# Gated linear attention: projections by seven products of half blocks, level factors made in place by doubling

**Profiler page.** The page is one execution under the profiler, slowest core; times in us unless marked ns, Lnnn a source line. Parts: engine busy times, 40 slices in busy tenths (PEclk is TensorE's granted clock), DMA queues, the critical chain, the costliest instruction groups (busy, mean ns, idle before and its releaser), DMA issues.

```text
span 3685.4 us, 54608 instructions
## 1 busy us (share of the span) xinstructions
PE 3558.8 (97%) x22490; PEld 2351.3 (64%) x22490; DVE 1982.4 (54%) x3490; ACT 1276.6 (35%) x2385; POOL 1027.1 (28%) x1008
## 2 busy tenths in 40 slices
PE   8999999999999999999999999999999999999998
PEld 4555555665668876676676657444455544878887
DVE  3544453355445335777777764344677742454543
ACT  3443443222231114444444441675445431011000
POOL 2212121222210004666666660122454430000000
PEclk9999999999999999999999999999999999999999
DMA  5121111011112121101111011121010111312221
GB/s 222 63 78 69 49 63 52 35 35 46 35 57 81 69 108 47 47 25 47 47 47 47 30 47 66 55 101 71 33 47 19 44 58 60 114 69 92 85 79 55
DMA packets 27255, 229.82 MB, mean 62 GB/s; under 512 B 2816, under 2 KB 6528, under 8 KB 9472
## 3 DMA queue, kind: packets, MB, share of 16 engines
q1 hardware_dynamic: 27008, 226.33, 16.5%
HBM read 224.22 MB, written 2.10 MB: 61 GB/s over the span
## 4 chain that ended last, share of the span: by engine, by line
PE 87%; DVE 6%; ACT 3%; issue 2%; POOL 1%; DMA 1%; SPq 0%; DVEq 0%; POOLq 0%; ACTq 0%
PE bank L1212 12%; PE bank L1505 9%; PE bank L1431 7%; PE bank L1849 7%; PE bank L1515 5%; PE bank L1876 4%; PE bank L1628 3%; PE bank L1495 3%; PE bank L1587 2%; PE bank L1767 2%; PE bank L1337 2%; PE bank L1594 2%; PE bank L1370 2%; PE bank L1159 2%; PE bank L1813 2%
## 5 line engine op out<-in xcount | busy, mean ns | idle before, releaser
L1505 PE MATMUL bank<-hT,ring 128*128 128x256 f32 (+1 forms) x1024 | 349.8, 490 | 0.0
L1212 PE MATMUL bank<-xT,ring 128*128 128x384 f32 x896 | 323.4, 494 | 2.2 <-ACT Y L1991 2.1
L1505 PEld LDWEIGHTS bank<-hT,ring 128*128 128x128 f32 x1024 | 189.6, 190 | 122.0 <-issue 108.1
L3488 POOL TENSOR_TENSOR ring<-ring 128x512 f32<-128x512 f32 x112 | 146.4, 1325 | 428.8 <-DMA ring<-in_w 427.1
L1212 PE MATMUL bank<-hT,ring 128*128 128x384 f32 x672 | 244.2, 495 | 0.1
L1212 PEld LDWEIGHTS bank<-xT,ring 128*128 128x128 f32 x896 | 161.2, 190 | 108.0 <-issue 15.4
L1628 PE MATMUL bank<-hT,ring 128*128 128x512 f32 x384 | 178.8, 599 | 4.8 <-ACT Y L1966 4.8
L1515 PE MATMUL bank<-ring,hT 128*128 128x128 f32 x1536 | 182.0, 277 | 0.0
L1515 PEld LDWEIGHTS bank<-ring,hT 128*128 128x128 f32 x1536 | 176.3, 192 | 2.1
L1212 PEld LDWEIGHTS bank<-hT,ring 128*128 128x128 f32 x672 | 122.1, 191 | 81.8 <-issue 17.4
L3651 POOL TENSOR_TENSOR hT<-hT,arena 128x512 f32<-128x512 f32 x3 | 5.1, 1724 | 558.6 <-ACT arena L1903 558.6
(11 more groups left out here) (589 smaller groups left out, 7705.3 us busy)
## 6 DMA issues: line engine op xcount, KB each, us to landing
ring<-in_w SPq DMA_DIRECT2D x51, 2048.0 KB, 8.4
ring<-in_w SPq DMA_DIRECT2D x45, 1024.0 KB, 4.8
ring<-in_w SPq DMA_DIRECT2D x20, 1280.0 KB, 5.5
ring<-in_w SPq DMA_DIRECT2D x10, 1536.0 KB, 7.4
ring<-in_w SPq DMA_DIRECT2D x8, 1408.0 KB, 5.9
ring<-in_w SPq DMA_DIRECT2D x6, 512.0 KB, 3.4
xT<-in_xT SPq DMA_DIRECT2D x1, 3072.0 KB, 14.6
xT<-in_xT SPq DMA_DIRECT2D x4, 512.0 KB, 7.5
```

The source lines that it names most:

```text
L1212: ins = e.matmul(bank[spot["st", kind, n, at]][:, 0:384], left[:, k], right[:, k], start=first and k == 0, stop=k == 3, skip_group_check=True)
L1505: ins = e.matmul(m[:, 0:b - a], w[:, k, sl(1 + d)], hT[:, k, a:b], start=k == 0, stop=k == 7)
L3488: e.tensor_tensor(s[:, i], l, r, op).then_inc(up("st_s", (kind, n, i)), 1)
```

**Timings so far.**

| what | value |
|---|---|
| time, median of 3 runs (lowest to highest) | 3687.05 us (3684.85 to 3688.73) |
| time of the profiled execution | 3687.2 us |
| its span, first to last instruction | 3685.4 us |
| TensorE matmuls busy over the span | 3558.8 us (97%) |
| VectorE, ScalarE, GpSimd busy over the span | 1982.4 us (54%), 1276.6 us (35%), 1027.1 us (28%) |
| mean granted TensorE clock | 0.994 of full speed |

**Computes.**

```python
def project(h):
    q, f_fwd, f_bwd, i, z = _split_cols(h @ w_in, C_SIZES)

    def decay(f_pre):
        f = lb + (1.0 - lb) * jax.nn.sigmoid(f_pre.astype(F32))
        return _bht(_heads(1.0 - f, HG_HEADS)), _bht(_heads(jnp.log(f), HG_HEADS))

    rec = (_bht(_heads(jax.nn.silu(q), HG_HEADS)), _bht(_heads(i, HG_HEADS)), (decay(f_fwd), decay(f_bwd)))
    return rec, z
...
# one chunk of one direction; lf is the log of the decay, and both directions are summed
b = jnp.cumsum(lfc, axis=2)
o = jnp.einsum('bhtk,bhkv->bhtv', qc * jnp.exp(b), S)
pair = jnp.exp(jnp.where(tri, b[:, :, :, None, :] - b[:, :, None, :, :], -jnp.inf))
a = jnp.einsum('bhtk,bhtsk->bhts', qc, pair * kc[:, :, None, :, :])
o = o + jnp.einsum('bhts,bhsv->bhtv', a, vc)
bL = b[:, :, -1:, :]
S = jnp.exp(bL[:, :, 0])[..., None] * S + jnp.einsum('bhsk,bhsv->bhkv', kc * jnp.exp(bL - b), vc)
```

**Modification.** The two forget projections of a head form one block product: half of the features and half of the tokens on one side, the forward and the backward gate on the other. It is made with seven products of half blocks (four blocks of 128 features by 384 tokens) where eight would be the plain count. The values of two heads are made the same way, with tokens as rows. The sums of weight halves are made by GpSimd (four of 512 elements per partition for each product), the differences of the activations once by VectorE (four of 1536 elements) in the stage ahead, and the seven results are drained by ScalarE and VectorE into the outputs. The weights come in slabs of 1 MB: forget gates per head, queries and values per pair of heads.

The level factors are products of decays now. They begin as the decayed queries and the keys of both directions, levels run from width 1 to 64, and each level is made in place from the one before by multiplying half of the blocks by the total decay of the neighbouring block; the totals are doubled in width as well. The states, which used exponentials of their own, use the factors after the last level. The seven exponentials of a head's levels, the logarithm of the decay and its cumulative sum are gone; a copy by ScalarE that packs the keys is there for widths under 32, and a cumulative product for the 256 context tokens. The order of work is a list of chunks with fixed times (1.29, 1.39, 1.72 us) into which eleven ticks of a head are placed.

```diff
-        made += [("zc_s", p + 1)] * (p < 6) + [("zcp", p)]
+        made += [("zc_s", p + 1)] * (p < 6) + [("zcp", p)] + [("gs_t", p - 2)] * (2 <= p < 6)
...
-def gl_project(j):
-    made = [[("gl_q", j, c)] for c in range(4)]
-    late = [[("gl_qd", j)]]
-    for d in range(2):
-        f = [[("gl_f", j, d, 0, c)] for c in range(4)] + [[("gl_f", j, d, 1, c)] for c in range(2)]
-        for group in f:
-            made.append((late.pop(0) if late else []) + group)
-        late = [[], [("gl_g", j, d)], [("gl_lg", j, d)], [("gl_b", j, d)]]
-    for i in range(6):
-        made.append((late.pop(0) if late else []) + [("gl_v", j, i)])
+def gs_pair(kind, n):
+
+    made = [[("gs", kind, n, c)] + [("gs_r", kind, n, c // 2 - 1)] * (c > 0 and c % 2 == 0) for c in range(14)]
+    if kind == "f":
+        made[13] += [("gs_r", kind, n, 6), ("gl_fe", n, 1), ("gl_fe", n, 0), ("gl_g", n, 1), ("gl_g", n, 0)]
+    else:
+        made[13] += [("gs_r", kind, n, 6)]
     return made
+
+
+def gs_sums(kind, n):
+    return [("gs_s", kind, n, i) for i in range(4)]
+
+
+def gl_queries(n):
+    made = [[("gl_q", j, c)] for j in (2 * n, 2 * n + 1) for c in range(4)]
+    made[5].append(("gl_qd", 2 * n))
+    made[7].append(("gl_qd", 2 * n + 1))
+    return made
...
 def gl_jobs():
     for j in range(16):
-        for d in range(2):
-            yield [[("gl_k", j, d)], [("gl_t", j, d)], [("gl_u", j, d)]]
-        yield [[("gl_d0", j)], [("gl_d1", j)], [("gl_d2", j)]]
-        for li in range(7):
-            yield [[("gl_e", j, li)], [("gl_x", j, li)], [("gl_m", j, li)], [("gl_a", j, li)]]
-        yield [[], [], [], [("gl_o", j)], [("gl_n", j)], [("gl_y", j)]]
+        yield [[("gl_i", j), ("gl_d0", j), ("gl_c", j), ("gl_p", j, 0)], [("gl_d1", j), ("gl_m", j, 0)], [("gl_d2", j)], [("gl_a", j, 0)]]
+        yield []
+        for li in range(1, 7):
+            yield [[("gl_x", j, li)] + [("gl_p", j, li)] * (li < 5), [("gl_m", j, li)], [("gl_a", j, li)]]
+        yield [[("gl_x", j, 7)]]
+        yield [[("gl_t", j, 0)], [("gl_u", j, 0)]]
+        yield [[("gl_t", j, 1)], [("gl_u", j, 1)], [("gl_o", j)], [("gl_n", j)], [("gl_y", j)]]
+
+
+GL_LEAD = 5.0
 
...
 def gl_steps():
-    made = [s for g in gl_project(0) for s in g]
-    heads = pipeline(gl_jobs(), True)
-    for j in range(16):
-        side = iter(gl_project(j + 1) if j < 15 else [])
-        if j == 15:
-            side = iter(gl_last())
-        for n in range(11):
-            made += next(side, []) + next(heads)
-            for _ in range((1 if n < 9 else 2) if j < 15 else n in (3, 6)):
-                made += next(side, [])
-        if j < 15:
-            for group in side:
-                made += group
-    for group in heads:
-        made += group + next(side, [])
+    made, filler, begins, at = [], [], [], 0.0
+    for j in range(-1, 15):
+        units = [("f", 0), ("q", 0)] if j < 0 else [("q", (j + 1) // 2), ("f", j + 1)] if j % 2 else [("v", j // 2), ("f", j + 1)]
+        if j >= 0:
+            begins.append(at)
+        for kind, n in units:
+            chunks = gl_queries(n) if kind == "q" else gs_pair(kind, n)
+            for group in chunks:
+                filler.append((at, group))
+                at += GL_TIME[kind]
+    begins.append(at)
+    paired = [n for n, (_, group) in enumerate(filler) if group[0][0] == "gs" and group[0][3] == 0]
+    kinds = [filler[n][1][0][1:3] for n in paired]
+    for n, kind in zip(paired, kinds[1:]):
+        for i, step in enumerate(gs_sums(*kind)):
+            filler[n + 2 + 3 * i][1].append(step)
+    made += gs_sums("f", 0)
+    begins = [t + GL_LEAD for t in begins]
+    ticks = [begins[j] + i * (begins[j + 1] - begins[j]) / 11 for j in range(15) for i in range(11)]
+    heads = pipeline(gl_jobs())
+    filler = iter(filler)
+    t, group = next(filler)
+    for tick in ticks:
+        while group is not None and t <= tick:
+            made += group
+            t, group = next(filler, (0.0, None))
+        made += next(heads)
+    while group is not None:
+        made += group
+        t, group = next(filler, (0.0, None))
+    side = iter(gl_last())
+    for n, group in enumerate(heads):
+        made += group + next(side, []) + (next(side, []) if n < 11 and n % 3 else [])
     for group in side:
         made += group
     return made
...
+            def gs(kind, n, c):
+                p, half = divmod(c, 2)
+                name = "gl" + kind
                 if c == 0:
-                    take(proj, ("gl_f", j, d, s), ("gl_f_exp", (j, d, s)))
-                w, m = open_w["gla"][0], bank[spot["gl_f", j, d, s]]
-                for k in range(step * c, step * c + step):
-                    ins = e.matmul(m[:, 0:b - a], w[:, k, sl(1 + d)], hT[:, k, a:b], start=k == 0, stop=k == 7)
-                if k == 7:
-                    ins.then_inc(up("gl_f_mm", (j, d, s)), 1)
-
-            def gl_v(j, i):
-                g = i // 4
-                if i in (0, 4):
-                    take(proj, ("gl_v", j, g), ("gl_v_copied", (j, g)))
-                w, m, (a, b) = open_w["gla"][0], bank[spot["gl_v", j, g]], TILE[i]
-                for k in range(8):
-                    ins = e.matmul(m[:, sl(i % 4)], hT[:, k, a:b], w[:, k, sl(3)], start=k == 0, stop=k == 7)
-                if i in (3, 5):
-                    ins.then_inc(up("gl_v_mm", (j, g)), 1)
-                if i == 5:
-                    give("gla", "gl_v_mm", (j, g))
+                    slab(name, 8)
+                    spot["gs_slab", kind, n] = open_w[name][1]
+                    take(proj, ("gs", kind, n, 0), ("gs_v", (kind, n, 6)))
+                if c == 2:
+                    take(proj, ("gs", kind, n, 1), ("gs_v", (kind, n, 5)))
+                (g, u, sums), (h1, h2) = gs_factors(kind, n), ST_H
+                at, left, right, first = ((0, g[:, 0:4], hT[:, 0:4, h1], True), (1, sums[:, 1], gl_T[1], True),
+                                          (0, g[:, 4:8], hT[:, 4:8, h1], False), (1, sums[:, 2], gl_T[2], True),
+                                          (0, sums[:, 0], gl_T[0], True), (1, u[:, 4:8], gl_T[3], False),
+                                          (0, sums[:, 3], hT[:, 4:8, h2], False))[p]
+                if half == 0:
+                    if p in (1, 3, 4, 6):
+                        q.wait_ge(*on("gs_s", (kind, n, {1: 1, 3: 2, 4: 0, 6: 3}[p])))
+                    if p in (1, 3, 4, 5):
+                        q.wait_ge(*on("gs_t", {1: 1, 3: 2, 4: 0, 5: 3}[p]))
+                    if p in (2, 4):
+                        q.wait_ge(*on("gs_a", (kind, n, p - 2)))
+                    if p in (3, 5, 6):
+                        q.wait_ge(*on("gs_v", (kind, n, {3: 1, 5: 3, 6: 4}[p])))
+                m = bank[spot["gs", kind, n, at]]
+                if kind == "v":
+                    for i, k in [(i, k) for i in range(3) for k in range(4)][6 * half:6 * half + 6]:
+                        ins = e.matmul(m[:, sl(i)], right[:, k, sl(i)], left[:, k], start=first and i == k == 0, stop=k == 3,
+                                       skip_group_check=True)
+                else:
+                    for k in (2 * half, 2 * half + 1):
+                        ins = e.matmul(m[:, 0:384], left[:, k], right[:, k], start=first and k == 0, stop=k == 3,
+                                       skip_group_check=True)
+                if half:
+                    ins.then_inc(up("gs_mm", (kind, n, p)), 1)
+                if c == 13:
+                    give(name, "gs_mm", (kind, n, 6))
+                    proj.next()
...
             def gl_m(j, li):
-                m = take(work, ("gl_m", j, li), ("gl_a_level", (j, li)))
-                q.wait_ge(*on("gl_ql", (j, li)))
-                q.wait_ge(*on("gl_kl", (j, li)))
-                x = gl_QK[spot["gl_qk", j, li]]
-                for kc, qc, p in squares_of(LEVELS[li]):
-                    ins = e.matmul(m[p, qc], x[:, 512:1024][:, kc], x[:, qc], start=True, stop=True)
+                m, size = take(work, ("gl_m", j, li), ("gl_a_level", (j, li))), 1 << li
+                q.wait_ge(*(on("gl_high", (j, li)) if li else on("gl_q_one", j)))
+                if li:
+                    q.wait_ge(*on("gl_low", (j, li)))
+                if size < 32:
+                    q.wait_ge(*on("gl_key_pack", (j, li)))
+                for kc, qc, p in squares_of(size):
+                    keys = gl_kp[:, kc] if size < 32 else gl_level(j, KEYS[0], KEYS[1], kc, size)
+                    ins = e.matmul(m[p, qc], keys, gl_level(j, QUERIES[1], QUERIES[0], qc, size), start=True, stop=True)
                 ins.then_inc(up("gl_m_mm", (j, li)), 1)
 
...
+            def gs_r(kind, n, p):
+                if p not in (0, 2):
                     return
-                a, b = BOTH[s]
-                q.wait_ge(*on("gl_f_mm", (j, d, s)))
-                q.wait_ge(*(on("gl_b", (j, 0, 1)) if d else on("gl_q_done", j)))
```

(235 more changed lines are left out.)

167 lines of the change are left out of this document (30 added, 137 removed).

**After the run.** New time over old: 1.0111, so slower.

The changed kernel takes 3728.19 us (median of 4 runs, 3724.35 to 3729.36) against 3686.64 us before: a ratio of 1.0111, 95% interval 1.0098 to 1.0123, or 41.6 us slower. The forecast was 3640 us.

The account below looks back on a forecast made before the run. The prediction took TensorE to bound the changed stage. From 3687 us it took 63 us of shorter TensorE stream and added 18 us of waits (14 and 4 at the tail): 3642, predicted as 3640 us, range 3618 to 3676.

Parts of the forecast that it names:

- The bound: In the changed stage TensorE is the bound, 400.00 us busy of 400; only its shorter stream or new waits move the end.
- The shorter stream: TensorE's forget and value products in the changed stage get shorter: 4.0 us per head, 63 us over 16 heads.
- The values: Value products of two heads on TensorE: 22.2 us become 19.4 us, 1.4 us less per head.
- The forget products: Forget pair of a head on TensorE: 20.6 us become 18.1 us, priced by columns, 2.6 us less.
- the list of new waits: TensorE waits for in-place level factors, packing copies and drains of the seven products: 14 us, plus 4 us at the tail.
- 4 us at the tail: Charge of 4 us at the tail, where the states now come after the last level.
- The named way to be slower: Level chain misses its slot by 1.0 us at each of 112 levels: 3740 us; chance of slower 0.09.

**Why the prediction was wrong.**

The forecast was 3640 us: 63 us less work for TensorE and 18 us of new waits. The kernel took 3728 us, 41.6 us more than before. In the changed stage TensorE was busy for 35.0 us less and idle for 74.2 us more.

**The main cause.** After seven odd heads the new list of steps puts ten ScalarE passes for the next head's forget gates (6.9 us) ahead of two short copies of the turned keys (0.65 us on the chain) that TensorE needs at once to make the states; once, after an even head, they stand ahead of the second pair of such copies. TensorE stands still for 4.7 us seven times and for 5.2 us once, 38.2 us in all, and each time runs some 4 us at the lower clock, about 2.2 us more. With the copies put ahead of the passes in seven of the eight places, by the order of ScalarE's and VectorE's steps alone, the kernel took 3673.56 us, 54.6 us less, and 11.7 us less than the 3685.22 us of the kernel before measured beside it. With the bad order put after even heads too it took 3768.86 us, 40.7 us more.

**The bound: right.** TensorE was busy for 100.01 us of the 100.01 us of two heads before. Only its stream and its waits mattered. VectorE, ScalarE and GpSimd each lost work (74.4, 48.1, 63.6 us per two heads became 59.9, 33.1, 42.3), and it bought nothing.

**The shorter stream: right in kind, 10 us too large.** The forecast took 4.0 us per head off TensorE, 63 us. With the order repaired TensorE is busy 93.38 us per two heads where it was 100.01 us: 6.6 us, or 53 us for the kernel. The values came out as forecast: from the start of one instruction to the start of the next they took 22.4 us per two heads before and 19.6 us in that kernel, 2.8 us less. The forget products fell short: 42.7 us became 38.6 us, 4.1 us less where 5.2 us were taken off. The forecast priced them by columns alone. The chain of waits shows what that leaves out, first two runs of the kernel before, then two of the changed kernel:

```profile
1723.87 3.44 PE bank L1505 x8
1737.37 3.63 PE bank L1505 x8
```

```profile
1659.96 1.29 PE bank L1599 x4
1598.23 2.79 PE bank L1599 x8
```

In each pair the first run comes behind matmuls of 128 columns and the second behind the level squares, the small matmuls of 32 or 64 columns that make one level's scores. In the first an instruction of 384 columns takes 0.32 us, as forecast; behind squares eight take 2.79 us, 0.35 us each. So a break by squares costs about 0.2 us, with the long instructions of before as with the shorter ones. The forget products of two heads are broken some ten times where it was some seven times, an estimated 0.6 us of the 1.1 us that are missing; the rest was not traced.

**The failed step: the list of new waits.** "I charge 14 us of such waits, and 4 us at the tail" counted the level chain and the drains and left out the copies of the turned keys. Measured in the stage: 38.2 us at the copies, 21.1 us for packed keys, 16.2 us for drains of the seven products, 75 us together without the clock. So the waits that the forecast did name were too small as well: 37 us for 14. With the order repaired TensorE is still idle for 39.0 us more in the stage than before and busy for 50.8 us less, where the forecast had 18 and 63 us; that is why that kernel, at 3673.56 us, still lies 34 us above the forecast. What would remove those waits was not tested. The forecast looked at VectorE and GpSimd for latency and at ScalarE only for its load, 192 us of 400. But ScalarE had been idle for 11.57 us when the passes began. What counted was which of two ready pieces of work stood first in an in-order queue. This was visible ahead of time in the diff: the passes are attached to the last chunk of the forget unit, and the turned keys come in a tick whose place moves against it from head to head.

**The clock: not considered.** Before, TensorE had no pause over two heads of the stage and the granted clock was 1.00. Now it falls to the lower level (1.2 GHz) at every long wait, and the granted clock over the stage went from 1.00 to 0.97. With the order repaired it was 1.00 again over two heads.

**The named way to be slower: wrong cause.** It had each level miss its slot by 1.0 us at 112 levels, 3740 us, close to the 3728 us measured. The time agrees by accident: the level squares waited 22 times, 21.1 us in all. With the factors' arithmetic cut to single elements the kernel still took 3697.12 us and the waits for the copies were 31.5 us; that arithmetic is worth 31.1 us, not the 112 us of the named way.

**What to carry to other kernels.**

When the bound engine has no idle time, ask of every result it needs from another engine not how busy that engine is but what stands ahead of the result in that engine's queue, and do it for every phase of a schedule whose parts move against each other: here even heads but one were fine and odd heads lost some 7 us each. A short copy that feeds the bound engine goes ahead of a long batch for the next head. A pause of TensorE should be priced with the slow stretch behind it, here 4.7 us and then 2.2 us.

**What the runs showed of the hardware that was not expected.**

A VectorE multiplication of very few elements took 1.1 us when a GpSimd operation was under way. In the kernel in which the multiplications of the level factors were cut down, all these are one element per partition (timeline, VectorE, then GpSimd):

```profile
1639.45 0.16 DVE L3092 TENSOR_TENSOR arena<-arena,cons 128x1 f32<-128x1 f32 x1 [0.24 <-POOL arena L3662]
...
1641.55 1.13 DVE L3092 TENSOR_TENSOR arena<-arena,cons 128x1 f32<-128x1 f32 x1 [0.18 <-POOL arena L3662]
```

```profile
1641.40 1.27 POOL L3636 TENSOR_TENSOR ring<-ring 128x512 f32<-128x512 f32 x1
```

Alone it takes 0.16 us; begun just behind GpSimd's 512-element subtraction of weight halves it takes 1.13 us and ends when that ends, at 1642.7 us. It holds over the whole trace of that kernel: of its 208 such multiplications the 61 that ran into a long GpSimd operation already under way took 0.75 us or more and ended within 0.02 us of its end, and the other 147 took 0.14 to 0.16 us. In the changed kernel the same step on 8 elements took 1073 ns on average and on 128 elements 404 ns. So GpSimd's sums of weights, which TensorE needs only a unit later, hold up VectorE's steps of the level chain, and 1.15 us of such a step stood between the sixth product's end and its drain ahead of ScalarE's ten passes. The Trainium skill, "GPSIMD Engine Reference", section "Specifications", says that GpSimd shares its SBUF interface with VectorE and that they contend where a VectorE instruction has two SBUF inputs; both are such instructions here, and the trace agrees. How much of the remaining waits this explains was not tested.
